# Expert pairs in blocks of two: all column-half products of a block in a row, then its full-array products

## The edit

Pairs go in blocks of two: gate and up products of pair p, down products of p - 2, gate and up of p + 1, down of p - 1, and then the transposes, choices, spreads and gathers of the block. The first block and the last two down products stand apart. The units are loaded in that order, and ScalarE and VectorE follow it. The last pair's down products go to two other banks. The dense path takes the same order of units; it does not run on these inputs.

```diff
+EXPERT_ORDER = ([("in", 0), ("in", 1), ("out", 0), ("in", 2), ("out", 1), ("in", 3)] +
+                [step for a in range(4, NE // 2, 2) for step in (("in", a), ("out", a - 2), ("in", a + 1), ("out", a - 1))] +
+                [("out", NE // 2 - 2), ("out", NE // 2 - 1)])
...
-    for p in range(NE // 2 + 1):
-        if p < NE // 2:
+    for kind, p in EXPERT_ORDER:
+        if kind == "in":
             for r in range(4):
                 u.append((("moe_in", p, r), [(n, 2 * p, r, 2, 0, 512, 1024 * g)
                                              for g, n in enumerate(("w_exp_gate_2", "w_exp_up_2"))]))
-        if p > 0:
+        else:
             for k in range(2):
-                u.append((("moe_out", p - 1, k), [("w_exp_down_2", 2 * p - 2, k, 2, 0, 1024, 0)]))
+                u.append((("moe_out", p, k), [("w_exp_down_2", 2 * p, k, 2, 0, 1024, 0)]))
     return u
...
             def choose_bank(p):
-                return rise_bank(max(p, 1))
+                return PB[(5, 0)[p]] if p < 2 else rise_bank(p)
+
+            def down_bank(p, h):
+                return PB[(4 if p == NP - 1 else 6) + h]
 
             def selected(q, t=1):
                 return S["sel"], 2 * q + t + 1
...
                 PE.wait_ge(*selected(q))
                 if p >= 2:
                     PE.wait_ge(S["ht"], p - 1)
+                    if q > 0 and p % PS == 1:
+                        PE.wait_ge(S["g_x"], 8 * q + 6)
                 elif p == 1:
-                    PE.wait_ge(S["ch"], 1)
-                    PE.wait_ge(S["cs_w"], 2)
+                    PE.wait_ge(S["g_x"], 5)
                 else:
                     PE.wait_ge(S["evict0"], K_LAST[0])
                     PE.wait_ge(S["const_r"], 5)
...
                 if q == 0 and 1 in parts:
                     PE.wait_ge(S["xn_lo"], 2 + 2 * (k // 2))
                 if q > 0 and k < 2:
-                    PE.wait_ge(S["yy_lo"], 2 * (PS * q - 2) + k + 1)
+                    PE.wait_ge(S["yy_lo"], 2 * (PS * q - 3) + k + 1)
                 elif q > 0 and k == 2:
                     PE.wait_ge(S["ht"], PS * q)
                 elif q > 0:
...
                         pe_gather(0, 5, (1,))
                         pe_gather(0, 6)
                         pe_gather(0, 7)
-                    elif p == 0 and r == 2:
+                    elif p == 0 and r == 3:
                         pe_choose(0)
+                        pe_choose(1)
                     elif p == 1 and r == 1:
                         pe_turn_hidden(0)
-                    if p < 2 and r == 3:
-                        pe_choose(p + 1)
                     if p > 0 and r == 0:
                         PE.wait_ge(S["ch"], p + 1)
                         PE.wait_ge(S["cs_w"], 2 * p + 2)
...
                     w = pe_raw(U["moe_out", p, k]).rearrange("p (e n) -> p e n", e=2)
                     if k == 0:
                         PE.wait_ge(S["ht"], p + 1)
-                        q = gather_after(p)
-                        if q:
+                        q = (p + 2) // PS
+                        if p % PS == PS - 2 and p + 2 < NP:
                             PE.wait_ge(S["g_x"], 8 * q + 8)
                         elif p > 0:
                             PE.wait_ge(S["yy_lo"], 2 * p)
                     for h in range(2):
                         for j in range(2):
-                            m = PE.matmul(PB[6 + h][64 * j:64 * j + 64, :], HT[p % 2][:, 128 * k + 64 * j:128 * k + 64 * j + 64],
+                            m = PE.matmul(down_bank(p, h)[64 * j:64 * j + 64, :], HT[p % 2][:, 128 * k + 64 * j:128 * k + 64 * j + 64],
                                           w[:, j, 512 * h:512 * h + 512], start=(k == 0), stop=(k == 1), skip_group_check=True)
                         if h == 1:
                             m.then_inc(S["used"], 1)
...
                 if p == 0:
                     PE.wait_ge(S["rank"], 1)
                     PE.wait_ge(S["g_x"], 8)
+                    PE.wait_ge(S["ch"], 2)
+                    PE.wait_ge(S["cs_w"], 4)
                 for t in range(2):
                     for h in range(2):
                         for i in range(2):
...
                                   start=(t == 0), stop=False, skip_group_check=True)
                 for k in range(4):
                     pe_gather(0, k, (1,))
-                for p in range(NP + 1):
-                    if p < NP:
-                        pe_rise(p)
-                    if 1 <= p <= NP:
+                pe_rise(0)
+                pe_rise(1)
+                pe_down(0)
+                pe_turn_hidden(1)
+                pe_choose(2)
+                pe_spread(0)
+                pe_choose(3)
+                for p in range(2, NP, 2):
+                    pe_rise(p)
+                    pe_down(1 if p == 2 else p - 2)
+                    pe_rise(p + 1)
+                    if p > 2:
                         pe_down(p - 1)
-                    if 2 <= p < NP - 1:
-                        pe_choose(p + 1)
-                    if 0 < p < NP:
-                        pe_turn_hidden(p)
-                    if 2 <= p < NP:
-                        pe_spread(p - 2)
-                    if p < NP and gather_after(p):
+                    pe_turn_hidden(p)
+                    if p > 2:
+                        pe_turn_hidden(p + 1)
+                    pe_spread(1 if p == 2 else p - 2)
+                    if p + 2 < NP:
+                        pe_choose(p + 2)
+                    if p == 2:
+                        pe_turn_hidden(p + 1)
+                    if gather_after(p + 1):
                         for k in range(8):
-                            pe_gather(gather_after(p), k)
+                            pe_gather(gather_after(p + 1), k)
+                    if p + 3 < NP:
+                        pe_choose(p + 3)
+                    if p > 2:
+                        pe_spread(p - 1)
+                pe_down(NP - 2)
+                pe_down(NP - 1)
                 pe_spread(NP - 2)
                 pe_last_spread()
 
...
                     act_gather(0, k)
                 act_choose(0)
                 act_choose(1)
-                for p in range(NP + 1):
-                    if p == 1:
-                        act_choose(2)
-                    if p < NP:
-                        ACTE.wait_ge(S["used"], U["moe_in", p, 3] + 1)
+
+                def tanh(p):
+                    ACTE.wait_ge(S["used"], U["moe_in", p, 3] + 1)
+                    if p >= 2:
+                        ACTE.wait_ge(S["ht_mm"], p - 1)
+                    ACTE.activation(HS[p % 2], rise_bank(p)[:, 0:256], ACT.Tanh, scale=0.5).then_inc(S["rise_t"], 1)
+
+                def results_hi(p):
+                    for h in range(2):
+                        if h == 0:
+                            ACTE.wait_ge(S["down_mm"], p + 1)
+                        else:
+                            ACTE.wait_ge(S["used"], U["moe_out", p, 1] + 1)
                         if p >= 2:
-                            ACTE.wait_ge(S["ht_mm"], p - 1)
-                        ACTE.activation(HS[p % 2], rise_bank(p)[:, 0:256], ACT.Tanh, scale=0.5).then_inc(S["rise_t"], 1)
-                    if p >= 1:
-                        for h in range(2):
-                            if h == 0:
-                                ACTE.wait_ge(S["down_mm"], p)
-                            else:
-                                ACTE.wait_ge(S["used"], U["moe_out", p - 1, 1] + 1)
-                            if p >= 3:
-                                ACTE.wait_ge(S["spread"], p - 2)
-                            ACTE.activation(YY[(p - 1) % 2][0][:, 512 * h:512 * h + 512], PB[6 + h][:, :], ACT.Copy).then_inc(S["yy_hi"], 1)
-                    if 2 <= p < NP - 1:
-                        act_choose(p + 1)
-                    if p < NP:
-                        ACTE.wait_ge(S["ht_mm"], p + 1)
-                        if p >= 2:
-                            ACTE.wait_ge(S["used"], U["moe_out", p - 2, 1] + 1)
-                        ACTE.activation(HT[p % 2], rise_bank(p)[:, 0:256], ACT.Copy).then_inc(S["ht"], 1)
-                        if p == NP - 1:
-                            ACTE.activation(unused, eps, ACT.Sqrt).then_inc(S["root"], 1)
-                        if gather_after(p):
-                            for k in range(8):
-                                act_gather(gather_after(p), k)
+                            ACTE.wait_ge(S["spread"], p - 1)
+                        ACTE.activation(YY[p % 2][0][:, 512 * h:512 * h + 512], down_bank(p, h)[:, :], ACT.Copy).then_inc(S["yy_hi"], 1)
+
+                def hidden(p):
+                    ACTE.wait_ge(S["ht_mm"], p + 1)
+                    if p >= 2:
+                        ACTE.wait_ge(S["used"], U["moe_out", p - 2, 1] + 1)
+                    ACTE.activation(HT[p % 2], rise_bank(p)[:, 0:256], ACT.Copy).then_inc(S["ht"], 1)
+
+                tanh(0)
+                hidden(0)
+                tanh(1)
```

(70 more changed lines are left out.)

## What the kernel has to compute

```python
def hierarchical_moe(xn, w_rg, b_rg, w_re, b_re, w_gate, w_up, w_down):
    ...
    cw = jnp.einsum('bsk,bskn->bsn', weights, jax.nn.one_hot(global_idx, N_EXPERTS, dtype=jnp.float32)).astype(xn.dtype)
    out = jnp.zeros_like(xn)
    for e in range(N_EXPERTS):
        hid = jax.nn.silu(xn @ w_gate[e]) * (xn @ w_up[e])
        out = out + (hid * cw[..., e:e + 1]) @ w_down[e]
    return out
```

## Where the time went without the edit

| | |
|---|---|
| Time, median of 3 runs (lowest to highest) | 960.51 us (959.89 to 960.51) |
| Profiled execution, span | 959.2 us |
| TensorE busy | 945.9 us (99%) |
| VectorE, ScalarE busy | 534.1 us, 470.1 us |
| Bytes loaded, mean rate | 223.48 MB, 233 GB/s |
| Stretch 740 to 760 us: DMA share, rate | 1.04, 399 GB/s |
| Stretch 724 to 728 us: DMA share, rate | 0.14, 54 GB/s |

### Profiler output for the unedited kernel

The page is one execution under the profiler, slowest core; times in us unless marked ns, Lnnn a source line. Parts: engine busy times, 40 slices in busy tenths (PEclk is TensorE's granted clock), DMA queues, the critical chain, the costliest instruction groups (busy, mean ns, idle before and its releaser), DMA issues.

```text
span 959.2 us, 13218 instructions
## 1 busy us (share of the span) xinstructions
PE 945.9 (99%) x5313; PEld 722.8 (75%) x5313; DVE 534.1 (56%) x848; ACT 470.1 (49%) x733; POOL 2.5 (0%) x12
## 2 busy tenths in 40 slices
PE   9999999999999999999999999999999999999995
PEld 8878887887889999999889887889873354545432
DVE  5888896775766555655676874676453212112113
ACT  5488665757345444444566756445453121212113
POOL 0000000000000000000000000000000000000000
PEclk9999999999999999999999999999999999999998
DMA  9945465435555555554554724376858999999994
GB/s 317 306 141 173 155 238 182 148 116 175 172 174 203 177 176 176 181 198 158 180 168 159 262 92 174 132 280 209 298 208 284 393 395 393 395 392 395 392 395 159
DMA packets 107265, 223.48 MB, mean 233 GB/s; under 512 B 10185, under 2 KB 15042, under 8 KB 107202
## 3 DMA queue, kind: packets, MB, share of 16 engines
q1 hardware_dynamic: 104896, 219.62, 64.4%
q10 hardware_dynamic: 2306, 2.99, 0.9%
HBM read 221.54 MB, written 1.05 MB: 232 GB/s over the span
## 4 chain that ended last, share of the span: by engine, by line
PE 83%; DVE 6%; DMA 3%; ACT 3%; issue 2%; SPq 1%; ACTq 0%; DVEq 0%
PE pb L487 18%; PE pb L489 18%; PE pb L488 18%; PE pb L2502 11%; PE pb L2525 6%; PE pb L2540 3%; PE pb L2469 2%; DMA raw<-in_w_in 2%; DVE wl L1562 2%; PE pb L577 2%; DMA GA<-in_w_exp_down 1%; ACT wh L1013 1%; PE pb L660 1%; PE pb L648 1%; PE pb L724 1%
## 5 line engine op out<-in xcount | busy, mean ns | idle before, releaser
L1562 DVE TENSOR_TENSOR wl<-raw,wh 128x2048 fp32r<-128x2048 f32 (+3 forms) x112 | 246.3, 2207 | 95.0 <-ACT wh L1013 94.7
L1013 ACT ACTIVATE wh<-raw 128x2048 fp32r<-128x2048 f32 (+3 forms) x112 | 206.7, 1852 | 108.3 <-PE pb L489 98.9
L487 PE MATMUL pb<-wh,th 128*128 128x512 f32 (+2 forms) x620 | 245.7, 396 | 0.2
L489 PE MATMUL pb<-wh,tl 128*128 128x512 f32 (+2 forms) x620 | 238.9, 385 | 0.0
L488 PE MATMUL pb<-wl,th 128*128 128x512 f32 (+2 forms) x620 | 238.6, 385 | 0.0
L487 PE MATMUL pb<-th,wh 128*128 128x256 f32 x528 | 152.5, 289 | 0.0
L488 PE MATMUL pb<-tl,wh 128*128 128x256 f32 x528 | 149.3, 283 | 0.0
L489 PE MATMUL pb<-th,wl 128*128 128x256 f32 x528 | 149.3, 283 | 0.0
L487 PEld LDWEIGHTS pb<-wh,th 128*128 128x128 f32 x620 | 116.5, 188 | 26.0 <-issue 4.1
L489 PEld LDWEIGHTS pb<-wh,tl 128*128 128x128 f32 x620 | 116.4, 188 | 23.3
L488 PEld LDWEIGHTS pb<-wl,th 128*128 128x128 f32 x620 | 116.7, 188 | 20.4
(11 more groups left out here) (410 smaller groups left out, 1071.0 us busy)
## 6 DMA issues: line engine op xcount, KB each, us to landing
raw<-in_w_in SPq DMA_DIRECT2D x31, 1024.0 KB, 5.2
raw<-in_w_up SPq DMA_DIRECT2D x16, 1024.0 KB, 5.6
raw<-in_w_down SPq DMA_DIRECT2D x16, 1024.0 KB, 4.8
raw<-in_w_exp_down SPq DMA_DIRECT2D x9, 1024.0 KB, 13.7
raw<-in_w_xkv SPq DMA_DIRECT2D x8, 1024.0 KB, 5.1
raw<-in_w_exp_gate SPq DMA_DIRECT2D x15, 512.0 KB, 11.8
raw<-in_w_exp_up SPq DMA_DIRECT2D x15, 512.0 KB, 11.5
S<-in_w_exp_down SPq DMA_DIRECT2D x6, 1024.0 KB, 13.2
```

The costliest lines, as they stand in the source:

```text
L487: PE.matmul(o, lh, rh, start=start, stop=False, skip_group_check=True)
L489: return PE.matmul(o, ll, rh, start=False, stop=stop, skip_group_check=True)
L1013: ACTE.activation(hi_of(i), raw_of(i), ACT.Copy).then_inc(S["hi"], 1)
L1562: DVE.tensor_tensor(lo_of(i), raw_of(i), hi_of(i).bitcast(F), ALU.subtract).then_inc(S["lo"], 1)
```

## On the chip

Run time stayed within half a per cent, up by 0.15%.

The changed kernel takes 961.86 us in the median of 20 runs (960.67 to 963.0) against 960.31 us for the kernel before in the same session (20 runs, 959.05 to 961.06): ratio 1.0015, interval 1.0009 to 1.0021. It is slower by 0.9 to 2.0 us; no change was forecast. The profiled execution has a span of 960.0 us (959.2 before).

The account below looks back on a forecast made before the run. TensorE and loads were taken to press nearly equally on the expert stage, with loads met at the end. A 15.1 us tail (last spread 948.7 against 948.46) and loads 0.43 us sooner were to cancel: 960.3 us, range 958.4 to 962.2.

Parts of the forecast that it names:

- no change was forecast: Whole kernel: 960.3 us predicted; chance 0.53 within 0.2%, 0.22 faster by more, 0.25 slower.
- the sum of the tail: End of expert stage: TensorE work behind the last wait for loads, 15.1 us, last spread starting at 948.7 against 948.46.
- two downs 6.86: Tail: down products of the last two pairs, 14 and 15, counted as 6.86 us of TensorE time.
- pair 0's spread: Early expert stage: this spread now waits for its results, taking about 1.5 us of the TensorE time saved.
- the loads set the end: Expert stage: TensorE time gained ahead of the wait for loads, some 3 us, only lengthens that wait.
- what an alternation costs: Switch between column halves and full array: 0.2 us each way; halving them saves some 3 us of TensorE time.
- the loads start sooner: Pair 0's choose moves behind its third unit: buffer released, and the whole stream of loads started, 0.43 us sooner.
- dry loads: Longer full-array stretch with a gather, 9 to 11 us without release: loads dry for one unit, 2.7 us, 963.2 us.

## Afterwards

### Why the prediction was wrong

**Main cause.** The changed kernel is slower (ratio 1.0015, interval 1.0009 to 1.0021) because of one wait behind the last loads. Pair 15's down products wait until ScalarE and VectorE have taken the results of pair 14's down products out of their two banks: 1.51 us of idle TensorE at 943.67. In the kernel before, pair 13's spread, 1.83 us of TensorE work, ran between the two and covered it. With this wait alone taken out the kernel took 959.84 us, ratio 0.9994 (0.9985 to 1.0003); with the wait kept and pair 13's spread put back between the two down products it took 960.15 us, ratio 0.9997 (0.9988 to 1.0006). Two different edits, each of which takes the idle time away, both give the time of before within its interval. Neither shows a gain over it: without the wait it still takes 0.35 us longer than before from the product on the fifth load from the end to the last spread (15.22 against 14.87), and the loads start some 0.6 us sooner; these runs cannot tell such small times apart.

The wait was not needed any more: the change gave pair 15's down products two banks of their own, and left the condition of the old banks in place.

**The step that failed: the sum of the tail.** The forecast of no change rested on this tail, the time from the last wait for loads to the start of the last spread: the sum put it at 15.1 us, "two downs 6.86" among it, as if the down products of the last two pairs ran in a row. It measured 16.99 us. The durations were right in their sum: without the wait the tail measured 15.22 us. What was put at nothing was the time in which TensorE works on nothing, 0.61 for ScalarE's copy, 0.70 for VectorE's subtraction, each beginning when the one before it was done, and about 0.15 to start again. The diff shows it in the condition kept ahead of the down products. The Trainium skill, "TensorEngine Tiling (Array Packing)", section "PSUM Bottleneck", says that tiling speeds up TensorE and not the emptying of PSUM. In this trace the emptying stands in TensorE's way at two places of the expert stage, these 1.51 us and 0.82 us at pair 0's spread; everywhere else in it other TensorE work covers the same copies. The time lies within the range of the forecast, 958.4 to 962.2 us, only because such a wait is little against 960 us; that does not bear the sum out.

**Right: the loads set the end, so TensorE time saved ahead of them is not seen.** Where the alternations between column-half and full-array products were halved, two pairs take 25.47 us of TensorE instead of twice 12.95, what a pair took before. For the five blocks of pairs 4 to 13 that is about 2 us (5 x 0.43); the forecast had 3 for all, pair 0's spread not taken off. But the waits for loads at the end grew from 2.4 to 4.2 us, and the fifth unit from the end (a unit is a load of 1 MB; it is the last that TensorE waits for after the change) was used 204.8 us after the first reuse of a buffer, against 205.2 before. With the choosing products of 12 pairs done twice, some 2.8 us of TensorE work ahead of the last loads, the kernel took 961.52 us, ratio 1.0014: the added work vanished in the waits just as the saved work had.

**About right in size: what an alternation costs.** The forecast was 0.2 us each way. Measured: 0.15 from the full array into column halves (7.02 against 6.87 for gate and up products), and about 0.2 the other way (two choosing products took 0.43 behind down products, four took 0.47 in the midst of full-array work, so two of these 0.24). The Trainium skill, "TensorEngine Tiling (Array Packing)", section "Key Properties", says that a change of tiling mode drains TensorE. The trace shows time lost at such changes, these 0.15 and 0.2 us; that a drain is what takes it, no run here shows.

**Right in direction, short in size: the loads start sooner.** Pair 0's choosing moved behind its third unit, and the first buffer is loaded again 0.75 us sooner by the traces, 0.59 without what the execution was ahead by at 691 us; 0.43 was forecast. No run tested this alone. By the traces the sum is: 0.75 sooner, 0.46 less for the loads (204.78 against 205.24; the executions of the variants gave 204.6 to 205.4, so this part may be chance), and 2.12 more in the tail, together 0.91 later at the last spread. The medians lie 1.55 us apart; the traces are of one execution each, and the runs of one kernel differ by up to 2.3 us.

**Too large: pair 0's spread.** 1.5 us of waiting were allowed; 0.82 us were idle (740 to 745 us), with the DMA share at 1.05 there; as TensorE time ahead of the last loads they should cost nothing, which no run tested alone.

**Not met: dry loads.** The way to a slower kernel that the forecast named, 2.7 us for a unit that starts late in the longer full-array stretches, did not occur: the DMA share stayed at 1.03 to 1.06 from 740 us until the last loads ran out, the 10 us with the first gather included.

### What to carry to other kernels

When loads set the end, split the time into the stream of loads and the tail behind its last piece, and judge a reordering by the tail: write the tail as a chain through all engines, each wait with its releaser, not as a sum of one engine's durations. Work that seems to stand in the way between two dependent steps may be what covers a copy on another engine; when it is moved, look for what it covered. When a tile or a bank is given to a step so that it need not wait, look whether the wait has gone too.

### What the runs showed of the hardware

With the DMA engines full (share 1.03 to 1.06 after the change), the stream of loads took nearly the same time whatever TensorE's pattern: from the first reuse of a buffer to the fifth unit from the end it took 204.6 to 205.4 us in five kernels whose releases came in bursts of six units or of twelve, with 14 buffers of 1 MB. A full-array stretch of 10.4 us without a release (816.81 to 827.19, after the change) did not lower the rate: 816 to 828 us gives 391 GB/s at a share of 1.04.
